# Second attention: four of the sixteen block moves of each head go from GpSimd's queue to the queue that loads the weights

**Profiler page.** The page is one execution under the profiler, slowest core; times in us unless marked ns, Lnnn a source line. Parts: engine busy times, 40 slices in busy tenths (PEclk is TensorE's granted clock), DMA queues, the critical chain, the costliest instruction groups (busy, mean ns, idle before and its releaser), DMA issues.

```text
span 3141.1 us, 41642 instructions
## 1 busy us (share of the span) xinstructions
PE 3109.7 (99%) x14860; PEld 2565.0 (82%) x14860; DVE 2142.6 (68%) x2582; ACT 1467.2 (47%) x1799; POOL 697.0 (22%) x1079
## 2 busy tenths in 40 slices
PE   9999999999999999999999999999999999999998
PEld 8888888888777888888888888888878877888886
DVE  6888885556887578888776764655665766555556
ACT  5444444445337444444444545545455544545443
POOL 1111107947660001111012000000000477110000
PEclk9999999999999999999999999999999999999999
DMA  8999986555442679999888567546866677777754
GB/s 261 293 313 303 298 268 214 195 189 196 141 156 97 206 240 297 299 297 312 256 290 266 195 186 212 170 152 173 163 154 185 204 187 173 208 204 214 228 184 151
DMA packets 440029, 685.53 MB, mean 218 GB/s; under 512 B 137352, under 2 KB 145808, under 8 KB 439232
## 3 DMA queue, kind: packets, MB, share of 16 engines
q1 hardware_dynamic: 384176, 567.21, 56.1%
q0 software_dynamic: 38288, 114.15, 14.6%
q10 hardware_dynamic: 17408, 2.10, 0.5%
HBM read 647.93 MB, written 2.10 MB: 207 GB/s over the span
## 4 chain that ended last, share of the span: by engine, by line
PE 93%; DVE 3%; DMA 1%; POOL 1%; ACT 1%; issue 1%; ACTq 0%; SPq 0%; DVEq 0%; POOLq 0%
PE acc L301 24%; PE acc L303 23%; PE acc L302 23%; PE acc L1059 3%; PE pst L1059 2%; PE pst L1061 2%; PE acc L1060 2%; PE acc L1061 2%; PE pst L1060 2%; PE pst L2845 1%; DVE w_lo L249 1%; PE pst L2526 1%; PE pst L2834 1%; POOL qb_t L870 1%; DMA w_raw<-in_ffn_w_up 1%
## 5 line engine op out<-in xcount | busy, mean ns | idle before, releaser
L249 DVE TENSOR_TENSOR w_lo<-w_raw,w_hi 128x1024 fp32r<-128x1024 f32 x1059 | 1314.0, 1247 | 821.0 <-ACT w_hi L242 812.2
L242 ACT ACTIVATE w_hi<-w_raw 128x1024 fp32r<-128x1024 f32 x1059 | 1120.6, 1060 | 1452.1 <-PE acc L303 1101.7
L301 PE MATMUL acc<-w_hi,act_hi 128*128 128x512 f32 (+1 forms) x3360 | 1318.2, 392 | 0.6 <-DVE w_lo L261 0.5
L303 PE MATMUL acc<-w_hi,act_lo 128*128 128x512 f32 (+1 forms) x3360 | 1301.8, 387 | 0.0
L302 PE MATMUL acc<-w_lo,act_hi 128*128 128x512 f32 (+1 forms) x3360 | 1301.3, 387 | 0.0
L301 PEld LDWEIGHTS acc<-w_hi,act_hi 128*128 128x128 f32 x3360 | 631.1, 188 | 130.6 <-issue 5.9
L303 PEld LDWEIGHTS acc<-w_hi,act_lo 128*128 128x128 f32 x3360 | 630.8, 188 | 127.8
L302 PEld LDWEIGHTS acc<-w_lo,act_hi 128*128 128x128 f32 x3360 | 631.2, 188 | 124.5 <-issue 1.4
L735 POOL DMA_DIRECT2D mod_ring<-in_w_mod x160 | 114.1, 713 | 975.1 <-DVE pst L755 773.0
L755 DVE SCALAR_TENSOR_TENSOR pst<-mod_ring,c_act,pst 128x512 f32<-128x512 f32 x285 | 214.7, 753 | 5.7 <-DMA mod_ring<-in_w_mod 0.3
L1059 PE MATMUL acc<-w_hi,g_hi 128*128 128x512 f32 x344 | 134.4, 391 | 1.2 <-DVE g_lo L879 1.1
(11 more groups left out here) (472 smaller groups left out, 2519.9 us busy)
## 6 DMA issues: line engine op xcount, KB each, us to landing
w_raw<-in_w_in SPq DMA_DIRECT2D x400, 512.0 KB, 4.0
w_raw<-in_ffn_w_down SPq DMA_DIRECT2D x168, 512.0 KB, 4.1
w_raw<-in_ffn_w_gate SPq DMA_DIRECT2D x160, 512.0 KB, 4.8
w_raw<-in_ffn_w_up SPq DMA_DIRECT2D x160, 512.0 KB, 6.4
mod_ring<-in_w_mod POOLq DMA_DIRECT2D x160, 512.0 KB, 5.6
w_raw<-in_w_out SPq DMA_DIRECT2D x64, 512.0 KB, 3.7
w_raw<-in_w_branch_a SPq DMA_DIRECT2D x32, 512.0 KB, 3.8
w_raw<-in_w_branch_b SPq DMA_DIRECT2D x32, 512.0 KB, 4.7
```

The source lines that it names most:

```text
L242: act.activation(weight_tiles(s)[0], w_raw[:, s % SLOTS, :], ACT.Copy).then_inc(w_hi_done, 1)
L249: dve.tensor_tensor(lo, w_raw[:, s % SLOTS, :], hi.bitcast(F32), ALU.subtract).then_inc(w_lo_done, 1)
L301: pe.matmul(o, xh, wh, start=k == 0, stop=False)
L303: mm = pe.matmul(o, xl, wh, start=False, stop=k == 2 * nch - 1)
```

**Starting point.**

| what | value |
| --- | --- |
| median of 3 runs | 3145.25 us (3145.01 to 3146.51) |
| the profiled execution's own time | 3142.93 us |
| its span, first to last instruction | 3141.1 us |
| PE busy | 3109.7 us, 99% |
| PEld busy | 2565.0 us, 82% |
| DVE busy | 2142.6 us, 68% |
| ACT busy | 1467.2 us, 47% |
| POOL busy | 697.0 us, 22% |
| second attention | about 2519 to 2686 us |

**Task.**

```python
def one(qblk):
    s = jnp.einsum('bqkgd,btkd->bkgqt', qblk, k_all).astype(jnp.float32) * scale
    p = jax.nn.softmax(s, axis=-1).astype(v_all.dtype)
    return jnp.einsum('bkgqt,btkd->bqkgd', p, v_all)
...
p = u @ w_in
o_a, z_a, q_b, z_b, g_l = _split(p, OUT_WIDTHS, N_KV)
...
return (jax.nn.sigmoid(g_a) * y_a + jax.nn.sigmoid(g_b) * y_b) @ w_out
```

**Change tried.** SP issues the four moves of group 2 of each head, POOL keeps groups 0 and 1 (eight DMAs), ACT keeps group 3. SP's stand in the stream of `x_ga`: head 0's ahead of its first load, head h's behind load 2h - 1 (counted from 0) and so ahead of load 2h, up to head 15. The loop of `x_ga` on SP is written out for it. ACT's and SP's moves count on one semaphore, POOL's eight on another, both up to 128 per head.

```diff
-        def stream_sp(sp, name, w, col0, first_k=0):
+        def stream_sp(sp, name, w, col0, first_k=0, behind=None):
...
                         load_chunk(sp, s + nch * m + j, cols(w, (2 * j + first_k) % (2 * nch), (i * 2 + m) * BLK + col0),
                                    c + nch * m + j)
-            pairs(sp, name, body, unrolled=bool(first_k))
+                        if behind is not None:
+                            behind()
+            pairs(sp, name, body, unrolled=bool(first_k) or behind is not None)
...
-        A2_GROUPS = ((3,), (0, 1, 2))
-        A2_MOVED = [16 * 4 * len(groups) for groups in A2_GROUPS]
+        A2_GROUPS = ((3,), (0, 1), (2,))
+        A2_MOVED = 16 * 4 * 2
...
-                for queue in range(2):
-                    pe.wait_ge(a2_moved[queue][head % 2], A2_MOVED[queue] * (head // 2 + 1))
+                for kind in range(2):
+                    pe.wait_ge(a2_moved[kind][head % 2], A2_MOVED * (head // 2 + 1))
...
+        def attention2_moves_sp(sp):
+
+            n = [0]
+
+            def behind():
+                n[0] += 1
+                if n[0] % 2 == 0 and n[0] // 2 < NH_B:
+                    attention2_move(sp, n[0] // 2, 2)
+            return behind
...
-                                  ).then_inc(a2_moved[queue][head % 2], 16)
+                                  ).then_inc(a2_moved[queue % 2][head % 2], 16)
...
-                stream_sp(sp, name, win2, col)
+                if name == "x_ga":
+                    attention2_move(sp, 0, 2)
+                stream_sp(sp, name, win2, col, behind=attention2_moves_sp(sp) if name == "x_ga" else None)
```

More of the change, by code:

```diff
@@ L2075, in build @@
             sem("a2_" + n) for n in ("scores", "max", "probs", "turned", "out", "fetched"))
-        a2_moved = [[sem(f"a2_moved_{q}{n}") for n in range(2)] for q in ("act", "pool")]
+        a2_moved = [[sem(f"a2_moved_{q}{n}") for n in range(2)] for q in ("engines", "pool")]
         gr_turned, gr_copied, gr_spread = sem("gr_turned"), sem("gr_copied"), sem("gr_spread")
@@ L2862, in attention2_step_dve @@
                 dve.wait_ge(a2_probs, u + 1)
-                for queue in range(2) if head >= 2 else ():
-                    dve.wait_ge(a2_moved[queue][head % 2], A2_MOVED[queue] * (head // 2))
+                for kind in range(2) if head >= 2 else ():
+                    dve.wait_ge(a2_moved[kind][head % 2], A2_MOVED * (head // 2))
                 dve.transpose(a2_blocks[:, head % 2, :, h, :, :].rearrange("p d b c -> p b d c"),
```

**After the run.** The kernel now needs 0.84% more time.

| | before | changed |
| --- | --- | --- |
| median | 3145.88 us (3145.01 to 3147.27, 4 runs) | 3173.68 us (3167.98 to 3174.47, 4 runs) |
| profiled execution | 3142.93 us, span 3141.1 | 3167.98 us, span 3166.2 |

The ratio is 1.0084, 95% interval 1.0073 to 1.0096: 27.8 us slower. The two profiled executions are 25.05 us apart. The forecast was 3170 in a range of 3147 to 3190, and +24.9 for the profiled execution. In what follows, *landing* is the time from a load's issue on SP to its arrival, and *the loop* is the circle of the prediction: SP's wait, its moves, the load behind them, round, split, transpose.

The account below looks back on a forecast made before the run. TensorE bounds the second attention; the change closes a loop through SP of 5.71 + 4.9, 10.6 us per head against 9.00. Sixteen turns add 24.9 to the profiled 3142.93, giving 3167.8; the median 2.3 higher, 3170, range 3147 to 3190.

Parts of the forecast that it names:

- The bound: Second attention, 2553 to 2667 us: TensorE is busy throughout, so nothing off TensorE can save time there.
- The removed moves: POOL loses four of twelve moves per head, 2.3 us; worth nothing in the steady part, 2.3 us at the start.
- The wake: SP resumes after the transpose it waits for: 0.15 us per head.
- The four moves: SP issues four moves per head ahead of a load: 2.62 us, from two moves taking 1.31 to 1.32 in the FFN.
- The landing L: Load behind SP's moves, issue to landing: 4.9 us, as 4.0 median plus 0.9 behind moves; ends 3.4 and 7.3.
- ACT at landing, and the 2.94 behind it: ACT starts rounding when the load lands, wait 0; round, split and transpose then take 2.94 us.
- The sum: Second attention: 10.6 us per head against 9.00, sixteen turns to the split of chunk 62, +24.9 us.
- The median: Whole execution: profiled 3167.8 us, the median of the runs 2.3 above it, so 3170.
- The signs: SP's moves right behind the transpose, ACT released by the load, transposes 9.7 to 12 apart, TensorE waiting 1 to 2 us per head.
- Late but hidden: Rival: the load comes late but TensorE's three split chunks, 13.5 us, or other slack cover it; 3145 us, chance 0.11.
- The moves don't touch the load: Rival: a load takes its fixed cost and bytes, about 3.3 us, whatever stands ahead; loop 9.0, 3145 us, chance 0.05.
- Faster: Rival: POOL's queue holds the stage, so every wait on a move goes, 9.0 us; 3136 us, chance 0.05.

Follow-up runs that it names:

- e_two_later: The changed kernel with SP's four moves of each head issued two loads later, behind load 2h + 1 of x_ga; 3144.42 us, 0.9999 of the kernel before.
- change_again: The changed kernel run once more, unaltered, as the measure for other runs on the same chip; 3177.88 us, 1.0098 of the kernel before.
- e_eight_moves: The changed kernel with SP issuing groups 1 and 2, eight moves per head, and POOL four; 3207.55 us, 1.0195 of the kernel before.

**Why the prediction was right.**

- **The bound.** As predicted, nothing was to be gained off TensorE in the body of the stage, and the loss is wait that was put on TensorE. The earlier trace rows against the same stretches after show it. On TensorE the 25 us stand as 20.5 us more of wait and 4.6 us of longer busy time, part of it at the lower clock (last section); the prediction has no clock in it, and with the loop setting the pace it needed none.
- **The removed moves.** Predicted 2.3 us at the start, in the change swallowed by the loop. Both are borne out: in e_two_later, which has the relief without the loop, the way from the first transpose to the last is 2.7 us shorter.
- **The wake.** 0.15 was taken from a load behind a split; it is 0.02 (2581.64 to 2581.66).
- **The four moves.** 2.62 predicted, 2.55 to 3.24 measured, mean 2.74, and 0.04 to the load.
- **The landing L.** 4.9 predicted, mean 4.84. The number was right, its reason was not: the step said "+0.9" because moves stand ahead on SP, taken from the feed-forward part, and eight moves ahead gave 4.12. What made the FFN's load land later was not looked for; it had another load in flight beside it as well (issued at 455.44 and landed 3.3 us later). So 4.0 plus 0.9 hit by luck: the stage's own 4.0 holds for a load behind a bare wait (3.99) and nearly for one behind eight moves, and what adds the 0.8 with four stays open.
- **ACT at landing, and the 2.94 behind it.** ACT starts with the landing, and 2589.03 to 2591.97 is 2.94, as in the earlier trace rows.
- **The sum.** Over the fifteen turns from head 0 to head 15 the terms are 0.03 for the wake, 2.80 for the moves with the way to the load, 4.80 from the load to ACT's start and 2.94 behind it, 10.57 in all, and 10.58 was measured, against 10.61. The last split came 25.06 us later, against 24.9. An agreement to 0.2 us is luck in part: fifteen turns took 158.63 us and not 159.15, while the way from the last transpose to the last split, with a landing of 5.8, took 10.73 and not 9.99.
- **The median.** It moved by 27.8: the three runs without a profile are 5.3 to 6.5 us above the profiled one, where before it was 2.1 to 4.3. For these last 3 us there is no trace. In change_again the loop was 11.04 with landings of 5.22 on average, and its profiled execution took 3179.89: the landing differs from one execution to the next, and that can be the cause here, but it isn't shown.
- **The signs.** SP's moves, ACT's releaser and DVE's wait came as named, and the second halves' transposes are 10.3 to 11.1 apart. TensorE waits 8.67 us once and then 0.59 to 2.00 us in each of thirteen steps, against 1 to 2.
- **The rivals.** "Late but hidden", with TensorE's three chunks in hand, fell: the in-order queues of ACT and DVE carry the lateness to the attention step long before the chunks run out. TensorE's waits in the stage are all on DVE's fetch, none on a split chunk. "The moves don't touch the load" fell too, though its figure for the load, 3.3, is not far from the 3.7 to 4.2 of a load with no move ahead. The Trainium skill's fit (DMA: Bandwidth & Descriptors, Anatomy of one DMA), an estimated 3.2 us, is under all of them; it is given for DMAs from GpSimd, and no load of this stage landed so fast: the fastest of the kernel before took 3.4, of the changed one 3.6. "Faster" was wrong for the change, and right as a mechanism: with the loop out of the way and eight moves off POOL, 5.1 us came back. POOL's lag at the start is what was left to win.

The Trainium skill (Trainium Kernel Development and Optimization, Key Constraints) says that DMAs issued from several engines share the same 16 DMA engines, and that spreading them saves only issue time. The runs agree on the issue time: what could be won was POOL's at the start, up to 6 us of the stage, and what was lost with twelve moves was SP's. The loss of the change itself is neither; it comes from the order on one queue. That the engines behind the queues are shared, no run here tests.

**What to carry to other kernels.**

A queue that prefetches hides its loads only by what stands ahead of them. Before a step with a wait is put into it, follow the load behind that step to its first consumer and on, through in-order queues, to the event for which the step waits: if they close a circle, add it up and compare it with the pace of the stretch. Under the pace it costs nothing, over it every turn pays, and one position in the program can decide (28 us here). And a queue's own issue time is a budget as well: twelve moves of 0.66 us and two loads did not fit in 9 us.

**What had not been expected.**

**A place without a price and with one.** The same four DMAs per head cost 28 us ahead of a load and nothing behind it.

**The clock behind a wait.** TensorE waits 8.67 us for step 7 in the changed kernel. The granted clock by 3 us stretches (columns as above; clock is third from the end):

```profile
2546.00:2549.00 3.00, 0.46 (x2) 0.00 (x0) 1.41 (x2) 2.38 (x4) 0.00 (x0) 0.98 0.48 176
2549.00:2552.00 3.00, 0.00 (x0) 0.00 (x0) 2.48 (x5) 2.95 (x4) 2.27 (x4) 0.50 0.28 44
2552.00:2555.00 3.00, 0.00 (x0) 0.00 (x0) 2.60 (x8) 1.79 (x3) 2.35 (x5) 0.50 0.91 136
2555.00:2558.00 3.00, 2.87 (x11) 2.70 (x12) 0.74 (x2) 0.93 (x1) 0.00 (x0) 0.50 1.03 340
2558.00:2561.00 3.00, 3.00 (x12) 2.35 (x11) 2.25 (x4) 0.80 (x3) 0.70 (x2) 0.81 0.02 6
```

It fell to 0.50, which is 1.2 GHz, while TensorE did nothing, and stayed there for the first work after it. Two matmuls in that stretch and one a little later:

```profile
2557.83 0.63 PE L303 MATMUL acc<-w_hi,act_lo 128*128 128x512 f32 x1
2558.26 0.63 PE L301 MATMUL acc<-w_hi,act_hi 128*128 128x512 f32 x1
...
2560.07 0.40 PE L301 MATMUL acc<-w_hi,act_hi 128*128 128x512 f32 x1
```

0.43 us from one to the next there, and 0.23 later. That is about 2 us once (an estimate from these rows), and since SP's loop sets the pace behind it, most of it is covered. It isn't new with the change either. The kernel before waits 4.24 us for the same step, and its clock falls too:

```profile
2549.00:2552.00 3.00, 0.00 (x0) 0.00 (x0) 2.39 (x6) 2.97 (x5) 3.00 (x6) 1.00 0.94 249
2552.00:2555.00 3.00, 2.44 (x10) 2.37 (x11) 2.93 (x7) 0.96 (x3) 2.38 (x5) 0.57 0.70 159
2555.00:2558.00 3.00, 3.00 (x13) 2.42 (x12) 0.36 (x2) 0.00 (x0) 2.75 (x5) 0.87 0.79 217
```

What is new is a second fall. After the waits of 0.59 to 1.89 us of the heads between, the clock stayed at 1.00. Behind the wait of 2.00 us that ended at 2687.93 it fell once more, for TensorE's work up to about 2692:

```profile
2689.00:2692.00 3.00, 3.00 (x9) 2.32 (x9) 0.52 (x2) 1.02 (x1) 3.00 (x6) 0.50 0.86 114
```

In e_eight_moves it fell behind the first wait, 12.16 us, and behind each of the seven waits of 3.19 to 4.27 us, but not behind one of 2.31 us that ended at 2624.70. With 2.00 us above, the length of the last wait alone doesn't tell whether the clock falls. Its mean over that execution is 0.990 where it was 0.998 before, and the same matmuls are busy for 3132.4 us where it was 3109.7. There the loop sets the pace, so the slower work mostly fills time in which TensorE would have waited.
